# Paired attention in a two-layer decoder kernel: where the second double's bias, eight projections and the division stand in their engines' order

## The chip, the cores and the metric

The kernel runs on the 8 NeuronCores of one Trainium2 chip. Each core computes one sequence of the batch of 8; nothing is exchanged between cores. The metric is the device time of the slowest core, in microseconds (us).

## What is computed

Two decoder layers over 2,048 tokens of width 1,024. A layer is a mixer (a gated linear attention group and a dilated softmax attention group side by side), a squared-ReLU MLP, and a gated per-layer input. The change touches only the dilated attention, 8 heads of 64, three patterns of dilation 1, 4 and 16, each a causal band of 128 strided keys:

```python
def dilated_branch(q, k, v, rel_bias, dil):
    ...
    logits = jnp.einsum('bnqrhe,bnkrhe->bnrhqk', qs, kb) * (E ** -0.5)
    ...
    logits = jnp.where(valid[None, :, None, None], logits + bias, NEG)
    m = jnp.max(logits, axis=-1, keepdims=True)
    e = jnp.exp(logits - m)
    s = jnp.sum(e, axis=-1)
    o = jnp.einsum('bnrhqk,bnkrhe->bnqrhe', e, vb)
    o = o / s.transpose(0, 1, 4, 2, 3)[..., None]
    lse = (m[..., 0] + jnp.log(s)).transpose(0, 1, 4, 2, 3)
...
    wts = jax.nn.softmax(jnp.stack(lses, axis=0), axis=0)
    o_dil = jnp.sum(wts[..., None] * jnp.stack(outs, axis=0), axis=0)
```

The mean weighted by the three log-sums equals one division: the sum of all three patterns' exp-weighted values over the sum of all their exps. The kernel computes that, without the maximum.

## The kernel before

Every engine has its own hand-written instruction order (functions `pe`, `act`, `dve`, `pool`, `sp`), and semaphores tie them. A layer runs front (norm, transposes, V), gla, dilated, out_proj, mlp, ple. The dilated stage is entered near 200 us in the first layer and near 1,109 us in the second.

**Doubles.** The stage treats head pairs 0 to 3, two heads (hh = 0, 1) at once. A pair is 19 doubles of four 128-query blocks (`DOUBLES`): four of kind 4 (dilation 16, chunks c = 0 to 3), then for each chunk kinds 0 and 1 (dilation 1) and 3 and 2 (dilation 4; chunk 0 has no kind 2). So there are 76 doubles a layer, numbered x, and 38 batches, batch b having doubles 2b and 2b + 1. The pairs begin at x = 0, 19, 38 and 57.

**TensorE (L612 to L716).** For a double, `biases(x)` writes the bias table into a buffer of two PSUM banks (4 matmuls, one in each 64x64 quadrant), and `products(x)` adds the 16 products of queries and keys (12 in the first kind 0 of a pair). There are two such buffers, so `biases(x)` waits for the exp of double x - 2. `weighted(x, hh)` multiplies the exps of a double and head by V, four matmuls, and adds into one of three rotating banks (4 to 6); a bank's first writer waits for VectorE to have emptied it (`bank_free`). Before its own weighting, a batch computes the next logits:

```python
if x < NX:
    biases(x)
    biases(x + 1)
    products(x)
    products(x + 1)
weighted(x - 2, 0)
weighted(x - 1, 0)
if b in PROJ_AT:
    project(1 + PROJ_AT.index(b) // 8, PROJ_AT.index(b) % 8)
weighted(x - 2, 1)
weighted(x - 1, 1)
```

`project` computes a quarter of the queries or keys of a later pair in bank 7, 8 matmuls of 512 columns. There are 8 projections a pair for pairs 1, 2 and 3; number (1, 0) is in batch 0, and `PROJ_AT` tells in which batches they are: 0 to 7, 9 to 16, 19 to 26. `products` of the first double of a pair waits until the pair's last projections are copied.

**ScalarE (L1024 to L1050).** One exp of 1,024 columns a double (L1028), into one of four buffers. When a chunk (unit) has ended and its sums are taken, `inverse` makes 1/sum by Ln (L1036) and Exp (L1039). It stands behind the two exps of the batch: the inverse of a unit ending with double e is in the batch of x - 4 or x - 3 = e.

**VectorE (L1353 to L1410).** `taken(x, hh)` empties a bank: for kind 4 a copy into `acc16` (L1372), at the end of a unit two additions, `nums` (L1381) and `sums` (L1384). `project` copies bank 7 to qT or kT (L1359, L1363). `mix` (L1392), called by `behind`, multiplies nums by the inverse into `mixT`; it stands at the head of the batch after that of the inverse. Its order in a batch: mix, taken of head 0, project, taken of head 1.

Unit ends are e = 6, 10, 14, 18 in pair 0, 25, 29, 33, 37 in pair 1, 44, 48, 52, 56 in pair 2 and 63, 67, 71, 75 in pair 3. After the last batch TensorE goes on with out_proj (L741).

Of the kernel before, what the change touches and what calls it, by code (L numbers as in the profile page):

```python
# [90 lines left out]
TARGETS = list(dict.fromkeys(_target(*d) for d in SUMS))  # L91
SLOT = {d: TARGETS.index(_target(*d)) for d in SUMS}
E16_AT = {t: n + 1 for n, t in enumerate(t for t in TARGETS if t[1])}
PROJ_AT = list(range(0, 8)) + list(range(9, 17)) + list(range(19, 27))

# [30 lines left out]
def build(n_layers=DEPTH):  # L128
# [155 lines left out]
    def bank(i):  # L284
        return PP[i // 2][:, (i % 2) * 512:(i % 2) * 512 + 512]
# [60 lines left out]
    def query1(pr, hh, nb):  # L346

        v = queries_of(pr)[64 * hh:64 * hh + 64, (nb // 4) * 512:(nb // 4) * 512 + 512].rearrange("p (r a) -> p r a", a=32)
        return v[:, :, 8 * (nb % 4):8 * (nb % 4) + 8]
# [5 lines left out]
    def query16(pr, hh, rho):  # L355

        v = queries_of(pr)[64 * hh:64 * hh + 64, :].rearrange("p (c q) -> p c q", c=4)
        return v[:, :, 32 * rho:32 * rho + 32]
# [16 lines left out]
    def pe():  # L375
# [220 lines left out]
        def dilated(l):  # L596
# [15 lines left out]
            def biases(x):  # L612
                g = l * NX + x
                pr, j = x // NDB, x % NDB
                if g >= 2:
                    nc.tensor.wait_ge(a_exp, g - 1)
                if x == 0:
                    nc.tensor.wait_ge(a_q0, (l + 1) * 4)
                    nc.tensor.wait_ge(v_k0, (l + 1) * 4)
                    nc.tensor.wait_ge(d_bias, 16 * (l + 1))  # L620

                    nc.tensor.wait_ge(v_att, (l + 1) * 16)
                    nc.tensor.wait_ge(v_orn, l * 16 + 14)
                elif x == 1:
                    nc.tensor.wait_ge(a_oln, (l + 1) * 16)
                    nc.tensor.wait_ge(v_orn, l * 16 + 15)
                c, kind = DOUBLES[j]
                lo = 128 if (kind == 0 and c == 0) else 0
                for kh in range(2):
                    for hh in range(2):  # L630
                        rows = slice(64 * hh, 64 * hh + 64)
                        nc.tensor.matmul(bank(2 * (g % 2) + hh)[64 * kh:64 * kh + 64, lo:512], lhsT=ident[rows, rows],  # L632
                                         rhs=biasM[rows, kind, pr, kh, :].unsqueeze(1).to_broadcast([64, (512 - lo) // 128, 128]),
                                         start=True, stop=False, skip_group_check=True)

            def products(x):
                g = l * NX + x
                pr, j = x // NDB, x % NDB
                if pr > 0 and j == 0:
                    nc.tensor.wait_ge(v_dq, (l * 3 + pr) * 4)  # L640
                    nc.tensor.wait_ge(v_dk, (l * 3 + pr) * 4)
                c, kind = DOUBLES[j]
                for i in range(1 if (kind == 0 and c == 0) else 0, 4):

                    for hh in range(2):
                        if kind == 4:
                            pattern, kb, qs = 2, RES16[4 * c + i], query16(pr, hh, 4 * c + i)
                        elif kind < 2:
                            pattern, kb, qs = 0, 4 * c + i - 1 + kind, query1(pr, hh, 4 * c + i)
                        else:  # L650
                            pattern, kb, qs = 1, 4 * (c - 3 + kind) + i, query4(pr, hh, c, i)
                        ks = keys_of(pr, hh, pattern, kb)
                        for kh in range(2):
                            ins = nc.tensor.matmul(bank(2 * (g % 2) + hh)[64 * kh:64 * kh + 64, i * 128:(i + 1) * 128],  # L654
                                                   lhsT=ks[:, 64 * kh:64 * kh + 64], rhs=qs, start=False, stop=(i == 3),
                                                   skip_group_check=True)
                ins.then_inc(p_qk, 1)
# [40 lines left out]
            for b in range(NX // 2 + 1):  # L698
                x = 2 * b
                if b == 0:  # L700
                    biases(0)
                    products(0)
                    last_squares(l)
                    project(1, 0)
                    biases(1)
                    products(1)
                    continue
                if x < NX:
                    biases(x)
                    biases(x + 1)  # L710
                    products(x)
                    products(x + 1)
                weighted(x - 2, 0)
                weighted(x - 1, 0)
# [4 lines that stand above are left out]
# [477 lines left out]
    def dve():  # L1196
# [155 lines left out]
        def dilated(l):  # L1352
            def project(pr, j):  # L1353
                b = pr
                tsl = slice((j // 2) * 512, (j // 2 + 1) * 512)
                nc.vector.wait_ge(p_dqk, (l * 4 + pr) * 8 + j + 1)
                src = bank(7)
                if j % 2 == 0:
                    v.tensor_scalar(out=qT[:, b % 2, tsl].rearrange("p (r b a) -> p r b a", b=4, r=4),  # L1359
                                    in0=src.rearrange("p (a b r) -> p r b a", b=4, r=4), scalar1=0.125, scalar2=None,  # L1360
                                    op0=ALU.mult).then_inc(v_dq, 1)
                else:
                    v.tensor_copy(out=kT[:, b % 2, tsl], in_=src).then_inc(v_dk, 1)  # L1363

            def taken(x, hh):

                pr, j = x // NDB, x % NDB
                c, kind = DOUBLES[j]
                tile = bank(4 + SLOT[x, hh] % 3)
                if kind == 4:  # L1370
                    nc.vector.wait_ge(p_pv, 2 * l * NX + PV_AT[x, hh])
                    v.tensor_copy(out=acc16[pr % 2][:, hh, c * 512:(c + 1) * 512], in_=tile).then_inc(v_e16, 1)  # L1372
                elif _unit_ends(c, kind):
                    up = slice(64 * hh, 64 * hh + 64)
                    sp_ = slice(64 * (1 - hh), 64 * (1 - hh) + 64)
                    k = (l * 4 + pr) * 4 + c
                    nc.vector.wait_ge(p_pv, 2 * l * NX + PV_AT[x, hh])
                    nc.vector.wait_ge(v_e16, (l * 4 + pr) * 8 + 8)
                    if k >= 2:
                        nc.vector.wait_ge(v_amix, k - 1)  # L1380
                    v.tensor_tensor(out=nums[up, c % 2, :].rearrange("p (s a) -> p s a", s=16),  # L1381
                                    in0=tile[up, :].rearrange("p (s a) -> p s a", s=16),
                                    in1=by_unit(acc16[pr % 2][up, hh, :], c), op=ALU.add).then_inc(v_num, 1)
                    v.tensor_tensor(out=sums[up, c % 2, :].rearrange("p (s a) -> p s a", s=16),  # L1384
                                    in0=tile[sp_, :].rearrange("p (s a) -> p s a", s=16),
                                    in1=by_unit(acc16[pr % 2][sp_, hh, :], c), op=ALU.add).then_inc(v_sum, 1)

            def mix(pr, c):
                k = (l * 4 + pr) * 4 + c
                nc.vector.wait_ge(a_rex, k + 1)  # L1390
                nc.vector.wait_ge(v_num, 2 * k + 2)
                v.tensor_tensor(out=mixT[:, 4 + pr, c * 512:(c + 1) * 512].rearrange("p (a b r) -> p a b r", b=4, r=4),  # L1392
                                in0=nums[:, c % 2, :].rearrange("p (r b a) -> p a b r", b=4, r=4),
                                in1=inv[:, :].rearrange("p (a b r) -> p a b r", b=4, r=4), op=ALU.mult).then_inc(v_amix, 1)

            def behind(x):
                if x >= 0 and x % NDB in CHUNK_END:
                    mix(x // NDB, CHUNK_END.index(x % NDB))

            for b in range(NX // 2 + 3):  # L1400
                x = 2 * b
                behind(x - 6)
                behind(x - 5)
                if 0 < x <= NX:
                    taken(x - 2, 0)
                    taken(x - 1, 0)
                if b in PROJ_AT:
                    project(1 + PROJ_AT.index(b) // 8, PROJ_AT.index(b) % 8)
                if 0 < x <= NX:
                    taken(x - 2, 1)  # L1410
                    taken(x - 1, 1)
# [292 lines left out]
```

## Time and profile before

| | us |
|---|---|
| median of 3 runs | 1839.39 (lowest 1838.99) |
| profiled execution | 1839.02 |
| its span, slowest core (core 3) | 1838.0 |
| spans of all cores | 1827.3 to 1838.0 |
| TensorE busy (matmul) | 1752.1, 95% |
| VectorE busy | 891.9, 49% |
| ScalarE busy | 889.1, 48% |

The profiled execution is 0.4 us from the median. Its span runs from the first to the last instruction of core 3; 1.0 us lie around it. The mean granted clock of the cores is 0.992 to 0.996 of full speed. In a row of the timeline, the first number is the start, the second how long the merged instructions took, and the bracket how long the engine had been idle before and what ended that.

### The profile page before, as it was taken

Reading aid. Unit: us, or ns where it says so; the run is one execution under the profiler, and the core shown is the slowest. Engines: PE = TensorE matmul, PEld = TensorE weight load, DVE = VectorE, ACT = ScalarE, POOL = GpSimd, SP = SyncE. Lnnn points to the kernel's source line nnn. Section 1 sums busy time; section 2 is a strip of 40 time slices with the busy share of each in tenths; the row PEclk is TensorE's granted clock in tenths of the full one; section 3 lists DMA queues with packets and bytes.
Section 4 is the critical chain, followed back from the end, with each engine's and each line's share of the span. In section 5 each row is a group of like instructions: output and inputs, shape, how many; then the busy total and the mean of one; then the engine's idle time right before and its main releaser. Section 6 shows DMA issues by size and latency. Waiting matters only on the chain.

```text
span 1838.0 us, 33380 instructions; the slowest of 8 cores (1827.3 to 1838.0 us)
## 1 busy us (share of the span) xinstructions
PE 1752.1 (95%) x12208; PEld 876.5 (48%) x12208; DVE 891.9 (49%) x1197; ACT 889.1 (48%) x1464; POOL 107.2 (6%) x118
## 2 busy tenths in 40 slices
PE   5999998899999999999999999989999999999998
PEld 2444565544444444444444455655444444444443
DVE  4557766684330055204675576766733202550075
ACT  6457676775511144115664586667655012440063
POOL 3000000000000000001020000000000000001000
PEclk9999999999999999999999999999999999999999
DMA  9803424724444544665854042375054445446565
GB/s 228 149 1 47 105 54 94 163 85 74 76 69 70 87 73 69 97 110 91 218 129 86 1 99 53 90 117 187 14 88 72 69 71 90 70 71 110 95 144 165
DMA packets 190109, 173.91 MB, mean 95 GB/s; under 512 B 89088, under 2 KB 175360, under 8 KB 189696
## 3 DMA queue, kind: packets, MB, share of 16 engines
q0 software_dynamic: 89776, 94.08, 33.6%
q1 hardware_dynamic: 100176, 77.69, 14.8%
q8 instruction: 103, 1.69, 0.4%
q14 instruction: 54, 0.44, 0.1%
HBM read 234.38 MB, written 23.07 MB: 140 GB/s over the span
## 4 chain that ended last, share of the span: by engine, by line
PE 83%; DVE 5%; ACT 5%; issue 4%; DMA 2%; ACTq 0%; DVEq 0%; SPq 0%; POOL 0%; POOLq 0%
PE pp L371 39%; PE pp L798 23%; PE pp L741 5%; PE pp L608 4%; PE pp L693 3%; PE pp L654 2%; PE pp L632 2%; PE pp L570 1%; DVE tmp L1439 1%; PE pp L553 1%; ACT ebf L1028 1%; DMA wbV<-w_in 1%; DVE h L1442 1%; PE pp L724 1%; DVE sums L1384 1%
## 5 line engine op out<-in xcount | busy, mean ns | idle before, releaser
L1454 DVE SCALAR_TENSOR_TENSOR hidT<-pp,sqr 128x512 bf16<-128x512 f32 x256 | 173.9, 690 | 413.8 <-ACT sqr L1115 413.8
L1115 ACT ACTIVATE sqr<-pp 128x512 f32<-128x512 f32 x256 | 150.7, 595 | 219.8 <-PE pp L371 189.8
L1134 ACT COPY fbuf<-pp 128x512 f32<-128x512 f32 x64 | 37.2, 581 | 388.2 <-PE pp L798 388.2
L798 PE MATMUL pp<-wbA,hidT 128*128 128x512 bf16 x1024 | 224.9, 379 | 0.0
L798 PE MATMUL pp<-wbB,hidT 128*128 128x512 bf16 x1024 | 223.6, 379 | 0.0
L371 PE MATMUL pp<-x2T,wbA 128*128 128x512 bf16 x1024 | 223.6, 379 | 0.0
L371 PE MATMUL pp<-x2T,wbB 128*128 128x512 bf16 x1024 | 223.6, 379 | 0.0
L1028 ACT ACTIVATE ebf<-pp 128x1024 bf16<-128x1024 f32 (+1 forms) x152 | 145.9, 1009 | 92.8 <-PE pp L654 91.4
L798 PEld LDWEIGHTS pp<-wbB,hidT 128*128 128x128 bf16 x1024 | 100.2, 98 | 120.8
L371 PEld LDWEIGHTS pp<-x2T,wbA 128*128 128x128 bf16 x1024 | 100.2, 98 | 120.8
L371 PEld LDWEIGHTS pp<-x2T,wbB 128*128 128x128 bf16 x1024 | 100.2, 98 | 120.8
L798 PEld LDWEIGHTS pp<-wbA,hidT 128*128 128x128 bf16 x1024 | 99.7, 98 | 118.5
L1439 DVE SCALAR_TENSOR_TENSOR tmp<-fbuf,rstd,gbc 128x1024 f32<-128x1024 f32 x32 | 41.1, 1284 | 214.6 <-ACT rstd L1151 195.6
L371 PE MATMUL pp<-wgt,hT 128*128 128x512 bf16 x512 | 115.7, 379 | 3.6 <-ACT sgm L1179 2.1
L693 PE MATMUL pp<-ebf,Vn 128*128 128x128 bf16 x1200 | 94.8, 225 | 19.9 <-DVE sums L1384 14.2
L741 PE MATMUL pp<-wout,mixT 128*128 128x512 bf16 x512 | 113.4, 379 | 0.0
L693 PEld LDWEIGHTS pp<-ebf,Vn 128*128 128x128 bf16 x1200 | 74.9, 100 | 40.6 <-issue 24.6
L371 PEld LDWEIGHTS pp<-wgt,hT 128*128 128x128 bf16 x512 | 49.9, 98 | 64.7 <-issue 5.2
L741 PEld LDWEIGHTS pp<-wout,mixT 128*128 128x128 bf16 x512 | 49.3, 98 | 56.2
L371 PE MATMUL pp<-wbV,xnT 128*128 128x512 bf16 x256 | 63.6, 397 | 2.8 <-DMA wbV<-w_in 2.8
L1179 ACT ACTIVATE sgm<-pp 128x512 f32<-128x512 f32 x64 | 37.7, 597 | 50.6 <-PE pp L371 41.3
L632 PE MATMUL pp<-biasM,ident_sb 64*64 64x512 bf16 (+1 forms) x608 | 52.2, 400 | 10.3 <-ACT ebf L1028 8.4
(150 smaller groups left out, 2233.1 us busy)
## 6 DMA issues: line engine op xcount, KB each, us to landing
h<-x SPq DMA_DIRECT2D x32, 512.0 KB, 12.1
wbA<-w_mlp_in POOLq DMA_DIRECT2D x16, 1024.0 KB, 8.6
wbB<-w_mlp_in POOLq DMA_DIRECT2D x16, 1024.0 KB, 8.6
wbA<-w_mlp_out POOLq DMA_DIRECT2D x16, 1024.0 KB, 8.2
wbB<-w_mlp_out POOLq DMA_DIRECT2D x16, 1024.0 KB, 8.3
Vn<-v_natural SPq DMA_DIRECT2D x16, 768.0 KB, 5.4
h_between<-h SPq DMA_DIRECT2D x16, 512.0 KB, 3.3
h<-h_between SPq DMA_DIRECT2D x16, 512.0 KB, 13.8
```

Source lines behind the costliest of these rows:

```text
L371: ins = nc.tensor.matmul(ps, lhsT=lhs_list[i], rhs=rhs_list[i], start=(i == 0), stop=(i == n - 1))
L608: ins = nc.tensor.matmul(bank(7), lhsT=wbs[j % 2][:, dc, pr * 128:(pr + 1) * 128], rhs=xnT[:, dc, tsl], start=(dc == 0), stop=(dc == 7), s ...
L632: nc.tensor.matmul(bank(2 * (g % 2) + hh)[64 * kh:64 * kh + 64, lo:512], lhsT=ident[rows, rows], rhs=biasM[rows, kind, pr, kh, :].unsqueez ...
L693: ins = nc.tensor.matmul(oc, lhsT=vt, rhs=ebf[:, (l * NX + x) % NE, hh * 512 + i * 128:hh * 512 + (i + 1) * 128], start=first, stop=(i == ...
L741: ins = nc.tensor.matmul(PP[t % 3][:, nb_ * 512:(nb_ + 1) * 512], lhsT=mixT[:, kc, t * 128:(t + 1) * 128], rhs=wout[:, kc, nb_ * 512:(nb_ ...
L798: ins = nc.tensor.matmul(bank(OB[tt]), lhsT=hidT[:, blk * 8 + fc, tt * 128:(tt + 1) * 128], rhs=wb[:, fc, :], start=(blk == 0 and fc == 0) ...
L1028: act_(out=ebf[:, g % NE, :].rearrange("p (h q) -> p h q", h=2)[:, :, lo:512], in_=PP[g % 2][:, :].rearrange("p (h q) -> p h q", h=2)[:, : ...
L1115: act_(out=sqr[:, q % 2, :], in_=bank(HB[q % 4]), func=AF.Square).then_inc(a_hsq, 1)
L1134: nc.scalar.copy(out=fbuf[:, tt, ch * 512:(ch + 1) * 512], in_=bank(OB[tt])).then_inc(a_fb, 1)
L1179: act_(out=sgm[:, t % 2, nb_, :], in_=bank((t % 2) * 2 + nb_), func=AF.Sigmoid).then_inc(a_sg, 1)
L1439: v.scalar_tensor_tensor(out=tmp4[:, :], in0=fbuf[:, i % 8, :], scalar=rstd[:, i % 8:i % 8 + 1], in1=gbc[:, 0, :], op0=ALU.mult, op1=ALU.m ...
L1454: v.scalar_tensor_tensor(out=hidT[:, fb * 4 + q // 2, (q % 2) * 512:(q % 2 + 1) * 512], in0=bank(HB[q % 4]), scalar=0.0, in1=sqr[:, q % 2, ...
```

## The change

Three things change, all in the dilated stage, in both layers.

1. TensorE: in a batch, `products(x)` comes ahead of `biases(x + 1)`, so double x has its logits complete before the wait for the exp of double x - 1.
2. `PROJ_AT`: the eighth projection of pair 1 moves from batch 7 to batch 8. Those of pair 3 move from batches 19 to 26 to batches 20 to 27. On TensorE and on VectorE alike. The first double of pair 1 (x = 19) is in batch 9 and that of pair 3 (x = 57) in batch 28, so in both cases the last projection is now in the batch just before, and `products` of that double waits behind the projection's copy on VectorE.
3. VectorE: `behind` (the mix) moves from the head of the batch to behind the takes of head 0 and the projection's copy, ahead of the takes of head 1.

No instruction is added or removed; no buffer changes.

```diff
-PROJ_AT = list(range(0, 8)) + list(range(9, 17)) + list(range(19, 27))
+PROJ_AT = list(range(0, 7)) + [8] + list(range(9, 17)) + list(range(20, 28))
...
                 if x < NX:
                     biases(x)
+                    products(x)
                     biases(x + 1)
-                    products(x)
                     products(x + 1)
                 weighted(x - 2, 0)
                 weighted(x - 1, 0)
...
             for b in range(NX // 2 + 3):
                 x = 2 * b
-                behind(x - 6)
-                behind(x - 5)
                 if 0 < x <= NX:
                     taken(x - 2, 0)
                     taken(x - 1, 0)
                 if b in PROJ_AT:
                     project(1 + PROJ_AT.index(b) // 8, PROJ_AT.index(b) % 8)
+                behind(x - 6)
+                behind(x - 5)
                 if 0 < x <= NX:
                     taken(x - 2, 1)
                     taken(x - 1, 1)
```

## Rows read from the trace of the kernel before

**Rows 1.** Page, busy time of each engine and its share of the span.
```profile
PE 1752.1 (95%) x12208; PEld 876.5 (48%) x12208; DVE 891.9 (49%) x1197; ACT 889.1 (48%) x1464; POOL 107.2 (6%) x118
```

**Rows 2.** Timeline, core 3, batch 4: start, length, engine, work, [idle before].
```profile
217.60 0.63 PE L632 MATMUL pp<-biasM,ident_sb 64*64 64x512 bf16 x8
...
218.06 0.63 PE L654 MATMUL pp<-q0T,k0T 64*64 64x128 bf16 x32
218.62 1.94 ACT L1028 ACTIVATE ebf<-pp 128x1024 bf16<-128x1024 f32 x2 [1.68 <-PE pp L654]
...
219.08 1.89 PE L608 MATMUL pp<-xnT,wbA 128*128 128x512 bf16 x8
...
221.35 0.63 PE L632 MATMUL pp<-biasM,ident_sb 64*64 64x512 bf16 x8
```

**Rows 3.** Timeline, core 3, batch 1, layer 0.
```profile
206.36 0.41 PE L632 MATMUL pp<-biasM,ident_sb 64*64 64x512 bf16 x4 [0.74 <-ACT ebf L1028]
...
207.60 0.62 PE L693 MATMUL pp<-ebf,Vn 128*128 128x128 bf16 x8
```

**Rows 4.** Timeline, core 3, batch 8 (no projection) and the start of batch 9.
```profile
232.75 0.63 PE L632 MATMUL pp<-biasM,ident_sb 64*64 64x512 bf16 x8
...
233.85 1.04 DVE L1392 TENSOR_TENSOR mixT<-nums,inv 128x512 bf16<-128x512 f32 x1 [0.68 <-ACT inv L1039]
234.80 0.69 DVE L1381 TENSOR_TENSOR nums<-pp,acc 64x512 f32<-64x512 f32 x1
235.52 0.69 DVE L1384 TENSOR_TENSOR sums<-pp,acc 64x512 f32<-64x512 f32 x1
...
236.36 0.38 PE L693 MATMUL pp<-ebf,Vn 128*128 128x128 bf16 x4 [1.75 <-DVE sums L1384]
...
236.67 0.63 PE L632 MATMUL pp<-biasM,ident_sb 64*64 64x512 bf16 x8
```

**Rows 5.** Timeline, core 3, end of batch 10, batch 11, start of batch 12.
```profile
244.82 0.68 DVE L1363 CAST kT<-pp 128x512 bf16<-128x512 f32 x1
...
244.85 0.57 PE L632 MATMUL pp<-biasM,ident_sb 64*64 64x512 bf16 x8
...
246.26 0.68 DVE L1384 TENSOR_TENSOR sums<-pp,acc 64x512 f32<-64x512 f32 x1
...
247.09 0.61 PE L693 MATMUL pp<-ebf,Vn 128*128 128x128 bf16 x8 [1.07 <-DVE sums L1384]
...
249.80 0.14 PEld L632 LDWEIGHTS pp<-biasM,ident_sb 64*64 64x64 bf16 x8
```

**Rows 6.** Timeline, core 3, batches 17 to 20 (starts of 17 and 21, ScalarE in 19).
```profile
268.43 0.63 PE L632 MATMUL pp<-biasM,ident_sb 64*64 64x512 bf16 x8
...
274.16 1.12 ACT L1036 ACTIVATE inv<-sums 128x512 f32<-128x512 f32 x1
...
275.91 1.92 ACT L1028 ACTIVATE ebf<-pp 128x1024 bf16<-128x1024 f32 x2
...
282.74 0.57 PE L632 MATMUL pp<-biasM,ident_sb 64*64 64x384 bf16 x8
```

**Rows 7.** Timeline, core 3, batch 33, a batch without projection or unit end.
```profile
330.98 0.41 PE L632 MATMUL pp<-biasM,ident_sb 64*64 64x512 bf16 x4 [0.51 <-ACT ebf L1028]
...
331.79 1.94 ACT L1028 ACTIVATE ebf<-pp 128x1024 bf16<-128x1024 f32 x2 [0.96 <-PE pp L654]
```

**Rows 8.** Windows (busy and count by engine, PEclk): tail, batches 30 and 31, core 0's batch 9.
```profile
313.41:349.78 36.37, 26.78 (x573) 20.77 (x571) 20.84 (x30) 26.29 (x29) 0.00 (x0) 0.91 0.78 117
...
1224.81:1232.51 7.70, 6.72 (x108) 4.96 (x106) 7.04 (x11) 5.27 (x6) 0.00 (x0) 0.58 1.15 158
...
236.00:240.00 4.00, 4.00 (x54) 2.47 (x47) 0.62 (x1) 3.24 (x4) 0.00 (x0) 0.61 0.01 4
```

**Rows 9.** Timeline, core 3, out_proj behind the dilated stage, layer 0.
```profile
349.78 17.43 PE L741 MATMUL pp<-wout,mixT 128*128 128x512 bf16 x80
...
360.45 1.02 ACT L1066 ACTIVATE junk<-pp 128x1024 bf16<-128x1024 f32 x1 [0.53 <-PE pp L741]
```

## The prediction

> **What bounds the kernel now.** I read the page first, for the busy shares: TensorE has work for 95% of the span, VectorE and ScalarE for half of it [rows 1]. So outside its gaps only TensorE's own work counts, and an edit that adds or removes none can gain only in the gaps. Then the timeline of the dilated stage, batch by batch. The reader is to see three regimes.
>
> Batches with a projection are mostly bound by TensorE. Batch 4 runs from 217.60 to 221.35 without a gap: eight biases 0.46 us, 32 products, 16 weightings and a projection, whose 8 matmuls take 1.73 us (1.89 less the overlap of the last). ScalarE waits for TensorE in it [rows 2].
>
> Some batches wait for a bank. In batch 8, which has no projection, TensorE stands 1.75 us until `sums` of a head 0 is done. VectorE had begun its mix first, after waiting for the inverse, and the take came behind it [rows 4]. Batch 11 waits 1.07 us for a `sums` of a head 1, issued in batch 10 behind the projection's copy [rows 5].
>
> The tail (batches 28 to the end) has no projections. It takes 36.4 us, of which TensorE is busy 26.8 and ScalarE 26.3 [rows 8]. Here exps and TensorE take turns: the second bias waits 0.51 us for an exp, and then both doubles' products have to be made before ScalarE, idle for 0.96 us, gets the next exp [rows 7]. Last I looked at where the stage hands over: out_proj's first tiles run without a gap and ScalarE waits for the third [rows 9], so what the stage ends earlier, the kernel ends earlier.
>
> **Part 1, products ahead of the second bias.** Nothing is added. The order has two more turns between bias and products in a batch. Between eight biases and the products there is no gap now: 0.46 us is two times 0.216 (one projection matmul's 512 columns) and 0.03 [rows 2]. So I price a turn at 0. Its upper bound is 0.09 us, what is left over between the work of one batch and the next, where the tile shape changes: 2 turns in some 24 TensorE-bound batches, in two layers, is 9 us. I take 0 because the shape stays the same here, and keep the 9 us for the range. Below nothing is excluded, as no work goes.
> In TensorE-bound batches double x is ready 0.22 us earlier for a ScalarE that isn't awaited: worth 0. In batch 1 half of the 1.02 us from products to weighting (206.57 to 207.60, 0.21 behind the bias of [rows 3]) is no longer behind the wait: **-0.5 us**. In the tail see below.
>
> **Parts 2 and 3 up to batch 11.** With the takes of head 0 first, the bank for the last weighting of batches 6, 25 and 27 is free in time; each then runs as batch 4 does. Batch 8, the same kind with a larger stall, took 3.92 [rows 4] against 3.75 [rows 2]; for these three I take 0.17 each: **-0.5 us**. Batch 27 gets its projection for nothing.
> Batches 7 to 11, counted from the start of 7. Batch 7 loses 1.73 us of projection: start of 8 at 2.0. ScalarE now runs late: batch 7's exps begin at 0.8, 0.92 us apart, and the inverse of unit 10 takes it from 2.9 to 4.7 (1.75 us from inverse to next exp, 274.16 to 275.91 [rows 6]). The second bias of batch 8 waits 0.4 us for an exp, then the projection fills the place of the stall; start of 9 at 6.2, against 7.7 before. Batch 9 waits 0.2 us for the exps behind that inverse: start of 10 at 10.3, of 11 at 14.4. So far 1.4 us gained. Now the cost. In batch 10 the mix (0.95 us to the next instruction, 233.85 to 234.80 [rows 4]) used to run before VectorE had anything to take; now it runs behind the projection's copy, and what comes behind is the head 1 `sums` for which batch 11 waits [rows 5]. That `sums` is 0.9 us later, TensorE's stall about 2.0 instead of 1.07, batch 11 5.85 instead of 4.95. Net for the five batches **-0.6 us** (20.2 against 20.8). The copy on which `products(19)` now waits is through 0.3 us before it is wanted; with the cover gone the price would be its 0.69 us. For `products(57)` cover is 0.1 us, and a miss costs as little.
>
> **Batches 17 to 20** take 14.3 us, from 268.43 to 282.74 [rows 6], with two projections. One goes (1.73). But the mix now stands between the takes of batch 17, the inverse of unit 33 starts 5.7 us after the start of 17 as it does now (274.16), its exps come at 7.5, and batch 20's first bias waits for them from 7.0 to 8.7. Start of 21 at 13.1: **-1.2 us**, 0.5 less than the projection.
>
> **Tail.** It gets no projection and keeps all its work. I went through it with the same durations (exp 0.92 apart, 1.17 from an exp's start to the bias it lets go, inverse 1.75, mix 0.95, nums and sums 0.72 each, 0.84 from `sums` to its bank). Starts of batches 29 to 37, from that of 28: 2.2, 6.0, 10.4, 13.0, 15.0, 17.4, 19.4, 23.1, 25.1; out_proj at 30.0. Before it is 36.4. Batch 29 gains 1.5 (take ahead of mix), batches 33 to 37 gain 0.5 to 1 each where ScalarE no longer idles; batch 30 loses 0.5 to the late takes. In the 36.4 there are about 2 us of TensorE gaps that nothing in the trace explains, and a clock of 0.91 [rows 8]; their like will be there again, so I put 31.5 for 30.0: **-4.9 us**. Bounds: ScalarE's 26.3 busy us can't be undercut, so at most -9; at least 0, if banks and not exps set the pace.
>
> **Clock.** After the stall of batch 8 core 0 ran its batch 9 at a clock of 0.61 over 4 us [rows 8]: 1.6 us lost at the half level. Batches 30 and 31 run at 0.58 behind a stall of two us. Batch 8's stall goes, but the longer one of batch 11 (2.0) and the new one of batch 20 (1.7) stand in front of TensorE-bound work. I count 0.75 of such losses a layer: **+1.2 us**.
> The Trainium skill speaks against the change here: Perfetto Trace Analysis, section Matmul Optimizations, says that the engine's power follows its use, so matmuls should run back to back. By that rule, taking filler out of batches 7 and 19 costs clock; the trace agrees for core 0. If it held for each of the two stalls on the slowest core, the sum would be -9 instead of -13.
>
> **Sum.** A layer: -0.5 - 0.5 - 0.6 - 1.2 - 4.9 + 1.2 = -6.5 us; two layers -13. The profiled execution took 1839.0 (span 1838.0 and 1.0 around it), 0.4 below the median: **1826 us**. Wout's load on POOL's queue waits for the last projection and starts a batch later, with some 30 us left before its use: nothing.
>
> **Rivals.**
> *The tail gains more* (0.17): TensorE is always ahead and ScalarE runs nearly through. The 26.3 us busy [rows 8] speak for it; the banks, which head 1's late takes still hold, against. Tail 27.5: 4 us a layer more, 1818.
> *The tail gains little* (0.17): banks and inverses hold it, as in batches 29 to 31 now, and the earlier logits only wait elsewhere. Tail 35: 3.5 us a layer less, 1833.
> *The clock takes a part* (0.16): TensorE falls to the half level behind both stalls in both layers on the slowest core, and in the tail once more: 4 x 1.6 less the 2.4 counted, and 1.6 in the tail, 1832. For it, core 0 and batches 30 and 31 [rows 8]; against, core 3 took the same 1.75 us stall and then batch 9 at full pace.
> *The mix is in the way (slower)* (0.08): head 1's takes come 0.95 us later at 32 unit ends, and each reaches TensorE, through a bank or an inverse. Price 30 us, less 2 counted: 1854. It makes the kernel slower once more than 14 of the 32 come through. For it: batch 11. Against: inside a pair a bank freed by head 1 is asked for two batches later.
> *No effect* is not a case of its own: batch 7 loses its projection whatever happens.
>
> **Numbers.** My forecast holds with chance 0.42, own range 1821 to 1831. The range 1816 to 1838 adds the small-gain and clock cases, most of the large gain, and half of the bound on the turns; it leaves out the slower case and the far end of the gain. A measurement of this kernel can tell about 2% from no change, 37 us. Faster by that needs every bound at its far end (0.01); slower by that needs the slower case and the turns together (0.02); within it 0.97.
>
> **What would show it.** In the changed profile: batch 7 near 2.0 us and 8 near 4.1, without a wait for `sums`; batch 11 longer, near 5.9, its wait for `sums` near 2 us; batch 19 near 2.4 and 20 near 6; batches 2 to 5 unchanged (a turn costs nothing); ScalarE's waits for products in the tail under half; the tail near 31. The prediction is wrong if batches 2 to 5 are longer by 0.1 or more, if the tail stays over 34, or if half-clock stretches stand in batches 11 and 20 on most cores.

## The result: 5.7 us faster instead of 13, and the profile after

| | before | after |
|---|---|---|
| median | 1840.73 us | 1834.93 us |
| ratio of the times, 95% interval | | 0.9969, 0.9958 to 0.998 |
| profiled execution: span of the slowest core | 1838.0 (core 3) | 1832.1 (core 0) |
| spans of all cores | 1827.3 to 1838.0 | 1821.6 to 1832.1 |

The change gains 0.31%, or 5.7 us of 1840.73. The forecast was 1826, 13 us down; its range of 1816 to 1838 holds the result, its likeliest case (1821 to 1831) doesn't. In some runs the cores of one die show a lower granted clock and take longer; the ratios leave these runs out and the medians, that of e9 below above all, don't, so where the two differ the ratio counts.

The page of the kernel after: span, busy times (for [rows 1]), DMA queues and the chain of work that ended last.

```profile
span 1832.1 us, 33185 instructions; the slowest of 8 cores (1821.6 to 1832.1 us)
...
PE 1739.9 (95%) x12013; PEld 877.7 (48%) x12208; DVE 893.6 (49%) x1197; ACT 891.1 (49%) x1464; POOL 107.2 (6%) x118
...
q0 software_dynamic: 89776, 94.08, 34.8%
...
q8 instruction: 103, 1.69, 0.4%
...
PE 85%; DVE 5%; issue 4%; ACT 4%; DMA 2%; ACTq 0%; DVEq 0%; SPq 0%; POOL 0%; POOLq 0%
```

TensorE's lower busy time is no saving: 195 of its matmul records are missing (12,013 of 12,208). The queue named q8 will matter below: 103 packets, 1.69 MB, so 16 KB each. (In the shares of the DMA engines a packet counts where it starts, so over a short stretch they can pass 100%.)

To see where the time went I took the start of each batch's first bias, on all eight cores in both layers, and averaged the 16 distances (single batches, in the text, are medians of the 16). A layer, in us:

| stretch | before | after | difference | forecast |
|---|---|---|---|---|
| batch 1 | 5.14 | 4.66 | -0.5 | -0.5 |
| batches 2 to 5 | 14.8 | 14.8 | 0.0 | 0 |
| batches 6, 25, 27 | 11.7 | 11.2 | -0.5 | -0.5 |
| batches 7 to 11 | 20.98 | 21.73 | +0.75 | -0.6, and the clock's +1.2 |
| batches 17 to 20 | 14.29 | 13.23 | -1.1 | -1.2 |
| tail, 28 to out_proj | 35.7 | 34.6 | -1.1 | -4.9 |
| whole stage | 144.84 | 141.89 | -2.95 | -6.5 |

Two layers make -5.9, close to the measured -5.7. The -0.6 that the table leaves out is mostly one batch: in layer 0 of the kernel before, batch 23 holds a TensorE gap of 1.3 to 2.4 us on three cores, of the kind that is looked at below, with half clock behind it on two of them; after, that batch is longer than usual by 0.5 us at most. Outside the stage nothing moved (1544 us in both). The large miss is the tail. (Half clock means the lower of the two levels of the granted clock, 1.2 instead of 2.4 GHz.)

The timeline of the kernel after, core 0: batches 7 and 8 ([rows 4]), then 11 ([rows 5]); columns as in [rows 2].

```profile
227.15 0.41 PE L632 MATMUL pp<-biasM,ident_sb 64*64 64x512 bf16 x4
...
229.16 0.41 PE L632 MATMUL pp<-biasM,ident_sb 64*64 64x512 bf16 x4
...
230.05 0.41 PE L632 MATMUL pp<-biasM,ident_sb 64*64 64x512 bf16 x4 [0.25 <-ACT ebf L1028]
...
233.35 0.41 PE L632 MATMUL pp<-biasM,ident_sb 64*64 64x512 bf16 x4
...
241.73 0.68 DVE L1363 CAST kT<-pp 128x512 bf16<-128x512 f32 x1
...
241.76 0.41 PE L632 MATMUL pp<-biasM,ident_sb 64*64 64x512 bf16 x4
...
242.44 1.04 DVE L1392 TENSOR_TENSOR mixT<-nums,inv 128x512 bf16<-128x512 f32 x1
...
244.24 0.69 DVE L1384 TENSOR_TENSOR sums<-pp,acc 64x512 f32<-64x512 f32 x1
...
245.07 0.61 PE L693 MATMUL pp<-ebf,Vn 128*128 128x128 bf16 x8 [2.15 <-DVE sums L1384]
...
247.79 0.41 PE L632 MATMUL pp<-biasM,ident_sb 64*64 64x512 bf16 x4
```

Batch 7 takes 2.01 us, batch 8 takes 4.19 and has lost its stall of 1.75 (what is left is a wait of 0.25 for an exp). In batch 11 VectorE goes copy, mix, nums, sums, and TensorE waits 2.15 us for that `sums`. The batch takes 6.03.

Core 3, batches 17 to 21 (for [rows 6]).

```profile
265.87 0.41 PE L632 MATMUL pp<-biasM,ident_sb 64*64 64x512 bf16 x4
...
269.18 1.05 DVE L1392 TENSOR_TENSOR mixT<-nums,inv 128x512 bf16<-128x512 f32 x1
...
271.82 1.09 ACT L1036 ACTIVATE inv<-sums 128x512 f32<-128x512 f32 x1 [0.95 <-DVE sums L1384]
...
274.69 0.41 PE L632 MATMUL pp<-biasM,ident_sb 64*64 64x512 bf16 x4 [1.64 <-ACT ebf L1028]
...
279.09 0.36 PE L632 MATMUL pp<-biasM,ident_sb 64*64 64x384 bf16 x4
```

The mix ends just before the `nums` and `sums` that the inverse waits for; the inverse starts 5.95 us after batch 17, the first bias of batch 20 waits 1.64, and batch 21 starts at 13.22. The forecast had 5.7, 1.7 and 13.1.

Windows (busy and count by engine, then PEclk, DMA share, GB/s) of core 3: both tails (the first answers to [rows 8]) and batch 11 of layer 1.

```profile
305.57:337.81 32.24, 24.96 (x572) 19.95 (x571) 22.83 (x32) 25.81 (x28) 3.51 (x4) 0.95 0.95 133
1202.83:1237.31 34.48, 26.21 (x573) 21.08 (x572) 23.19 (x33) 26.70 (x29) 3.50 (x4) 0.90 0.82 125
...
1139.00:1145.03 6.03, 3.88 (x64) 2.64 (x62) 5.23 (x9) 3.46 (x4) 0.00 (x0) 1.00 0.91 245
```

And of core 0: its tail and its batch 11 of layer 1.

```profile
1210.11:1248.21 38.10, 28.13 (x572) 22.14 (x572) 23.43 (x33) 26.49 (x29) 3.51 (x4) 0.87 0.80 113
1144.60:1152.30 7.70, 5.45 (x62) 3.16 (x62) 5.32 (x9) 3.45 (x4) 0.00 (x0) 0.78 0.84 191
```

The same tail takes 32.24 us on one core and 38.10 on another. Batch 11 takes 6.03 at full clock or 7.70 at a mean of 0.78; it is over 7 in 11 of the 16 cases, and 4.95 to 5.04 in all 16 before. In the tails POOL is now busy for 3.5 us, where it was 0 [rows 8]. It is issuing weight loads, two for out_proj and two for the MLP. They wait for the last projection (L608), which is now a batch later. Core 3, layer 0, before (its tail starts at 313.41), then after (305.57).

```profile
309.67 1.75 POOL L1541 DMA_DIRECT2D wout<-w_out  x2 [160.88 <-PE pp L608]
311.40 0.89 POOL L1558 DMA_DIRECT2D wbA<-w_mlp_in  x1
...
305.74 1.76 POOL L1541 DMA_DIRECT2D wout<-w_out  x2 [158.68 <-PE pp L608]
307.47 0.90 POOL L1558 DMA_DIRECT2D wbA<-w_mlp_in  x1
```

The data are on their way during the tail in both kernels. Only their start has moved, from just ahead of the tail to just inside it.

One stall of the new tail has a releaser. In batch 30 TensorE waits for a `sums` that comes behind the mix; core 3, layer 0, after.

```profile
314.68 1.91 PE L693 MATMUL pp<-ebf,Vn 128*128 128x128 bf16 x16 [1.64 <-DVE sums L1384]
```

It is 1.63 to 1.68 us in all 16 cases, and in all 16 half clock follows in batches 30 and 31, which take 4.79 and 3.66 us.

Where a slow tail loses its time: TensorE's timeline in batch 34 of layer 1, core 3, after.

```profile
1221.90 0.41 PE L632 MATMUL pp<-biasM,ident_sb 64*64 64x512 bf16 x4
...
1222.58 0.25 PE L654 MATMUL pp<-qT,kT 64*64 64x128 bf16 x4
...
1225.62 0.36 PE L654 MATMUL pp<-qT,kT 64*64 64x128 bf16 x12 [2.79 <-issue]
...
1226.14 1.02 ACT L1028 ACTIVATE ebf<-pp 128x1024 bf16<-128x1024 f32 x1 [1.09 <-PE pp L654]
...
1226.94 0.64 PE L632 MATMUL pp<-biasM,ident_sb 64*64 64x512 bf16 x4
```

TensorE stops after 4 of the 16 products and stands for 2.79 us, and the releaser is "issue": no engine, no semaphore. The DMA view of the same core, from 1223.2 to 1224.3 us (packets, MB, share of 16 engines), is this.

```profile
q0 software_dynamic: 130, 0.13, 105.3%
q8 instruction: 1, 0.02, 5.3%
```

One 16 KB packet of the queue called instruction comes inside the gap, while POOL's loads (q0) have all 16 DMA engines full. In the records that packet runs from 1223.27 for 0.94 us, and TensorE resumes 1.4 us after its end. The same place in the kernel before, core 3, has a gap too.

```profile
1241.70 0.36 PE L654 MATMUL pp<-qT,kT 64*64 64x128 bf16 x12 [2.01 <-issue]
```

Such gaps stand at a few fixed places of TensorE's program, 119 or 120 matmuls apart, the same in both kernels: in layer 1 mostly this one, among the products of batch 34, with 0.6 to 2.3 us before and 2.4 to 4.4 us after, over the cores, and sometimes one in batch 32; in layer 0 mostly in the weightings of batches 33, 35 or 37. How long a gap is follows from when its packet comes: the tails of the twelve kernels of this document have 181 such gaps over 0.5 us, and TensorE resumes 0.95 to 1.60 us after the end of a 16 KB packet in every one (1.22 to 1.60 in all but two).

### The profile page after: what moved, and what is told of

Read it like the earlier page. It is cut to its first block, busy times and chain, and to the rows that moved or that the text cites. A ratio compares the mean times of both kernels' runs of the same rounds, so it can differ in the third digit from the quotient of the medians.

```text
span 1832.1 us, 33185 instructions; the slowest of 8 cores (1821.6 to 1832.1 us)
## 1 busy us (share of the span) xinstructions
PE 1739.9 (95%) x12013; PEld 877.7 (48%) x12208; DVE 893.6 (49%) x1197; ACT 891.1 (49%) x1464; POOL 107.2 (6%) x118
## 3 DMA queue, kind: packets, MB, share of 16 engines
q0 software_dynamic: 89776, 94.08, 34.8%
q8 instruction: 103, 1.69, 0.4%
## 4 chain that ended last, share of the span: by engine, by line
PE 85%; DVE 5%; issue 4%; ACT 4%; DMA 2%; ACTq 0%; DVEq 0%; SPq 0%; POOL 0%; POOLq 0%
PE pp L371 40%; PE pp L798 23%; PE pp L741 4%; PE pp L608 4%; PE pp L693 3%; PE pp L632 2%; PE pp L654 2%; PE pp L570 1%; DVE tmp L1439 1%; PE pp L553 1%; DMA wbV<-w_in 1%; ACT ebf L1028 1%; DVE h L1442 1%; PE pp L724 1%; PE pp L403 1%
## 5 line engine op out<-in xcount | busy, mean ns | idle before, releaser
L632 PE MATMUL pp<-biasM,ident_sb 64*64 64x512 bf16 (+1 forms) x608 | 62.4, 399 | 11.0 <-ACT ebf L1028 7.9
L1381 DVE TENSOR_TENSOR nums<-pp,acc 64x512 f32<-64x512 f32 x64 | 44.1, 689 | 48.3 <-PE pp L693 46.9
```

## The experiments

Two theories were open. *Banks and order*: the tail, and batch 11, lose to the late mix, which holds up head 1's takes; without it the forecast gain is there. *Instructions*: in the tail the chain of waits is as short as forecast, but TensorE stands where a block of its instructions is late, because the MLP's weight loads keep the DMA engines full.

### The parts alone

**e1_order**: part 1 alone, on the kernel before.

```diff
                     biases(x)
-                    biases(x + 1)
                     products(x)
+                    biases(x + 1)
                     products(x + 1)
```

> The kernel before with part 1 alone (products of x ahead of the second bias); nothing is left out. My step: batch 1 goes from 5.11 to 4.63 us, batches 2 to 5 stay (3.65, 3.63, 3.74, 3.74), batch 11 stays at 4.95 without a half clock, batch 18 falls from 2.90 to 2.5. In the tail, the mix still stands at the head, so batch 29 stays at 5.4 and banks hold the rest: 1 to 2 us a layer less. Sum: 3 to 5 us faster than before. Rival one (the order brings the whole 5.8 us): 5 us or more, with batches 7 to 11 and 17 to 20 unchanged but for batch 18. Rival two (turns between bias and products cost): batches 2 to 5 each longer by 0.1 us or more.

Measured: ratio 0.995 (0.9932 to 0.9968), about 9 us faster, more than the 3 to 5 expected and at least as much as all three parts together (the intervals overlap; the stage takes 141.0 us, against 141.9 with all three). Batches 2 to 5 keep their lengths (3.65, 3.63, 3.74, 3.74), so the turns cost nothing. Batch 6 falls from 3.91 to 3.74 and batch 25 from 3.92 to 3.74 without part 3: with the first logits earlier the bank is free in time anyway. Batches 7 to 11 take 20.45, batches 17 to 20 take 12.69 with *two* projections, where no gain but in batch 18 was expected, and the tail 34.4. The weight loads stand where they were, and yet the gaps without a releaser add up to 3.0 us a tail, as in the changed kernel, against 1.6 before.

**e2_proj**: part 2 alone.

```diff
-PROJ_AT = list(range(0, 8)) + list(range(9, 17)) + list(range(19, 27))
+PROJ_AT = list(range(0, 7)) + [8] + list(range(9, 17)) + list(range(20, 28))
```

> The kernel before with part 2 alone (the eighth projection of pair 1 in batch 8, pair 3 in batches 20 to 27). My step: batch 7 at 2.0 us; batch 8 between 4.2 and 5.0, as its mix still waits at the head for an inverse that now comes later against TensorE; batch 11 stays at 4.95 and keeps full clock; batches 17 to 20 lose 1 us or less; batch 27 takes its projection for nothing (3.9). The tail unchanged. Sum 2 to 4 us faster. Rival: the projections alone bring nothing, since VectorE's mix at the head hands the time back in batches 8 and 20: within 1 us of before.

Measured: ratio 1.0005 (0.9995 to 1.0015), so no gain, where 2 to 4 us were expected. Batch 7 drops to 2.20, batch 8 rises to 5.48: the projection doesn't fill the stall, since the late `sums` behind it are still waited for. Batches 17 to 20 take 13.50 instead of 14.29. With the loads a batch later and the tail not shortened, its gaps add up to 2.2 us.

**e3_mix**: part 3 alone.

```diff
-                behind(x - 6)
-                behind(x - 5)
                 if 0 < x <= NX:
                     taken(x - 2, 0)
                     taken(x - 1, 0)
                 if b in PROJ_AT:
                     project(1 + PROJ_AT.index(b) // 8, PROJ_AT.index(b) % 8)
+                behind(x - 6)
+                behind(x - 5)
```

> The kernel before with part 3 alone (the mix behind the projection's copy). If the late sums of head 1 are what lengthens batch 11, batch 11 goes from 4.95 to 5.9 or 6.0, and to 7.6 where the clock falls to its half level behind the stall, on most cores, with batches 7 to 10 no longer than before; batches 6, 25 and 27 fall to 3.74. In the tail batch 29 gains 1 to 1.5 and batch 30 loses 0.9. Sum: the same to 3 us slower than before. Rival: batch 11 is longer only because batch 7 lost its projection and ScalarE is late; then it stays at 4.95 here.

Measured: ratio 1.0011 (0.9999 to 1.0023). Batch 8 gains (3.91 to 3.53), 25 and 27 gain 0.2 to 0.4, batch 29 gains 0.8; batch 11 goes to 6.02 with a stall of 2.14 on core 0 (5 of 16 cases over 7 us, not most), batch 30 to 4.97. The sum of 2 us slower is within what was expected.

**e4_mix_head**: the changed kernel with part 3 undone (parts 1 and 2).

> The changed kernel with part 3 undone (mix at the head, parts 1 and 2 kept). Part 3 alone lengthened batch 11 from 4.95 to 6.0 us, without a half clock. If the mix is the whole cause of batch 11, it is at 4.95 here and batches 7 to 11 take 20.8 us or less; batch 8, whose projection's copy stands behind the wait for a late inverse, is the price: 5.0 to 5.5 instead of 4.2. Batch 29 is back above 5. In sum, if parts 2 and 3 together bring nothing beyond part 1 (1832 us), this one lies within 3 us of part 1 alone; if part 3 is what costs, it is 2 us or more faster than the changed kernel.

Measured: ratio 0.9955 (0.9938 to 0.9972). Batches 7 to 11 take 20.47 and 17 to 20 take 12.16, against 21.73 and 13.23 with the mix moved; the stage takes 140.11 against 141.89. The intervals of the two ratios overlap, so the times alone don't tell this kernel from the changed one; the batches do.

**e5_mix_last**: the changed kernel with the mix behind the takes of head 1.

```diff
-                behind(x - 6)
-                behind(x - 5)
                 if 0 < x <= NX:
                     taken(x - 2, 1)
                     taken(x - 1, 1)
+                behind(x - 6)
+                behind(x - 5)
```

> The changed kernel with the mix behind the takes of head 1, at the end of VectorE's batch. If the mix between the copy and the takes of head 1 causes the longer stall and its half clock, batch 11 is back at 4.9 to 5.1 on all cores and layers (6.0 to 7.7 in the changed kernel) and batch 30 goes from 4.8 to 3.9; the sum is 3 to 6 us faster than the changed kernel, 1829 to 1832 us. If instead the clock falls anyway (a stall of a bit over 1 us is enough), batch 11 is at 6.6. If what shortens batch 30 is handed back behind a gap of TensorE in batches 34 and 35 in which nothing shown is waited for, the tail from batch 28 to out_proj stays at its 33 and 36 us and the gain is 3 us or less.

Measured: ratio 0.9963 (0.9951 to 0.9975), the same as the changed kernel, not 3 to 6 us faster. The timeline of core 0, batch 11, shows that it does what it should.

```profile
241.93 0.41 PE L632 MATMUL pp<-biasM,ident_sb 64*64 64x512 bf16 x4
...
243.33 0.68 DVE L1384 TENSOR_TENSOR sums<-pp,acc 64x512 f32<-64x512 f32 x1
...
244.16 0.61 PE L693 MATMUL pp<-ebf,Vn 128*128 128x128 bf16 x8 [1.07 <-DVE sums L1384]
...
244.65 1.03 DVE L1392 TENSOR_TENSOR mixT<-nums,inv 128x512 bf16<-128x512 f32 x1
...
246.88 0.41 PE L632 MATMUL pp<-biasM,ident_sb 64*64 64x512 bf16 x4
```

The mix stands behind the `sums`, the stall is 1.07 again, the batch 4.95 in all 16 cases, never at half clock; batches 28 to 31 take 0.8 us less. Yet the tail as a whole takes 35.4, because its TensorE gaps without a releaser add up to 4.7 us a layer, where they were 2.9. So the order theory explains batch 11, and in the tail only what batches 30 and 31 lose. That left the instructions.

### The weight loads moved

**e6_late_loads**: the changed kernel; POOL starts the MLP's weight loads only when VectorE has finished the eighth of out_proj's row tiles. The loads for out_proj stay.

```diff
                 wb = wbs[i % 2]
+                if i == 0:
+                    nc.gpsimd.wait_ge(v_est, l * 32 + 8)
                 if i >= 2:
```

> The changed kernel, in which POOL issues the MLP's first two weight loads (1 MB each in bf16, 2 MB read each) only when VectorE has taken eight tiles of out_proj, about 35 us later than now and still some 25 us ahead of their first use; wout's two loads stay where they are. Nothing is left out. Theory (the tail's gains are handed back in TensorE gaps behind an instruction-queue packet that comes late, because the weight loads fill the 16 DMA engines): the gaps of 1 to 4.7 us without a wait in batches 32 to 37 shrink to under 1 us in sum, the tail from batch 28 on falls from a mean of 33.1 and 36.1 us to about 31 in both layers, and the kernel is 5 to 8 us faster than the changed one, 1826 to 1830 us. Rival (the gaps come from TensorE's own rate through its instructions, not from the loads): tails and gaps stay. Rival two (the late loads meet out_proj's own loads or come too late for the MLP): the gain is lost behind the stage.

**e7_before_late_loads**: the same two lines on the kernel before.

> The kernel before with the same late loads. Theory: its tail has 1 to 1.5 us of such gaps a layer (means 35.1 and 36.2 us against 34.2 without), so it gains 1 to 3 us only, 1836 to 1839 us; the distance between this and the changed kernel with late loads is then 8 to 10 us instead of 5.8, most of it in batches 28 to 37. Rival: both gain the same 5 to 8 us, and the loads have nothing to do with how little the change brought in the tail.

Measured: 0.9942 (0.9924 to 0.996) for e6, 0.9988 (0.9978 to 0.9998) for e7. By these ratios the later loads bring 5 us in the changed kernel (the intervals of e6 and of the change overlap by a hair; the two stages together take 5.3 us less) and 2 in the one before. Tails in windows, core 3, and its batch 34 of layer 1 in the last line, e6:

```profile
307.67:339.20 31.53, 24.75 (x573) 19.81 (x572) 23.12 (x33) 26.57 (x29) 1.76 (x2) 0.95 0.48 69
1211.76:1243.74 31.98, 25.05 (x572) 20.12 (x571) 23.19 (x33) 26.52 (x29) 1.75 (x2) 0.95 0.43 69
...
1230.83:1234.11 3.28, 2.29 (x59) 1.73 (x57) 1.12 (x3) 3.08 (x5) 0.00 (x0) 1.00 0.00 0
```

And the timeline of that batch.

```profile
1231.51 0.25 PE L654 MATMUL pp<-qT,kT 64*64 64x128 bf16 x4
...
1232.07 0.36 PE L654 MATMUL pp<-qT,kT 64*64 64x128 bf16 x12 [0.32 <-issue]
```

The same 4 products, the same break after them, now 0.32 us instead of 2.79, and batch 34 takes 3.28 instead of 5.04. The tails' DMA share fell from 0.95 and 0.82 to 0.48 and 0.43. Over the 16 cases:

| | tail | of it TensorE gaps without a wait | at half clock |
|---|---|---|---|
| before | 35.7 | 1.6 | 6.2 |
| before, late loads (e7) | 34.8 | 0 | 5.6 |
| after | 34.6 | 2.9 | 6.4 |
| after, late loads (e6) | 32.1 | 0.2 | 4.2 |

Without the gaps the change is worth 2.6 us a tail; with them it is worth 1.1.

**e8_mix_last_late** (e5 with the late loads) and **e9_order_late** (part 1 alone with them):

> The changed kernel with the mix at the end of VectorE's batch and the late loads. With the mix last alone, batches 28 to 31 took 13.7 instead of 14.5 us and batches 32 to 37 gave all of it back (20.8 and 22.7 against 18.6 and 21.5). Theory: without the gaps batches 32 to 37 take about 17, the tail 30 to 31; 1823 to 1828 us, the fastest so far. Rival: batches 32 to 37 stay above 20, so something other than the loads holds TensorE there.

> The kernel before with part 1 alone and the late loads. Part 1 alone took 9 us off (1832 against 1841). Theory: its tail of 34.1 and 34.8 us, with batch 29 still at 5.2 and the mix at the head, falls to 32 to 33; 1826 to 1829 us. It tells what parts 2 and 3 are worth without the gaps: if e8 and e6 are not faster than this one, parts 2 and 3 bring nothing even in a tail without gaps.

Measured: 0.9925 (0.9909 to 0.994) for e8 and 0.9925 (0.9904 to 0.9946) for e9 (its lowest time is 1826.15 us). With the loads out of the way, e8 against e6 makes 0.0017 or 3 us for the mix at the end of the batch, but the intervals overlap; the stages (137.7 against 139.3 us) agree. Part 1 alone is again as good as all that was added to it: its tail takes 32.2 us, where that of e6 takes 32.1.

### A version from the findings

**e10_chosen**: part 1; the projection of batch 7 in batch 8, those of pair 3 left where they were; the mix last in the batch, except in batches 15 to 24, where it stays at the head; late loads.

```diff
-PROJ_AT = list(range(0, 8)) + list(range(9, 17)) + list(range(19, 27))
+PROJ_AT = list(range(0, 7)) + [8] + list(range(9, 17)) + list(range(19, 27))
...
-                behind(x - 6)
-                behind(x - 5)
+                if 15 <= b < 25:
+                    behind(x - 6)
+                    behind(x - 5)
...
                     taken(x - 1, 1)
+                if not 15 <= b < 25:
+                    behind(x - 6)
+                    behind(x - 5)
```

> Put together from what the runs showed: part 1, the eighth projection of pair 1 in batch 8, pair 3's projections where they were, the mix last in VectorE's batch except in batches 15 to 24 where it stays at the head, and the late weight loads. Batches 7 to 11 as with the mix last (19.5 us against 20.5 with part 1 alone), 17 to 20 as with part 1 alone (12.7 with two projections), tail 31 to 32: 136 to 137 us a stage against 144.8 before. 1820 to 1826 us, faster than every kernel so far. Rival: the half clock comes back behind batch 8 or 29 and takes 1.6 us in each stage; then it is no faster than the 1826 us of part 1 with late loads.

Measured: median 1823.32 against 1840.82, ratio 0.9899 (0.9882 to 0.9916): 18.6 us, three times the change's gain. (The intervals of e8 and e9 overlap this one by a little.) Windows of core 3: tail of layer 1, batch 11 of layer 1.

```profile
1203.90:1235.17 31.27, 24.78 (x573) 20.17 (x571) 22.23 (x32) 26.16 (x29) 0.00 (x0) 0.95 0.43 69
1141.57:1146.52 4.95, 3.87 (x62) 2.63 (x60) 4.86 (x9) 2.82 (x3) 0.00 (x0) 1.00 0.80 198
```

Batches 7 to 11 take 19.5, batches 17 to 20 take 12.7, the tail 30.9, with 0.1 us of gaps on average; the stage takes 136.0 against 144.8 before and 138.5 in e9.

## Why the prediction missed

**The step that failed is the tail, "so I put 31.5 for 30.0: -4.9 us".** Measured -1.1. Two things in it were wrong. The walk gave a tail of 30.0 at full clock, and the tail without gaps takes 32.1. And of the gaps the prediction says "their like will be there again", and they grew. The 1.5 between 30.0 and 31.5 stands for gaps and clock, so the sum sets 30.0 against an old tail of 34.9. The kernels with late loads (e6 and e7) have hardly a gap, and against them the miss of 3.8 us a layer splits so:

- *The walk was short*, 2.1 us: 32.1 instead of 30.0. Of it 1.4 are in batches 30 and 31, at 4.8 and 3.6 us instead of 4.4 and 2.6. Most of it is put down to the clock, by comparison and not by a run of its own: half clock follows batch 30's stall in all 16 cases, and in e5 and e10 (mix at the end) the cases where the clock held there have 4.42 and, but for one, 2.62 us, which is what was walked. The rest is 0.2 in batches 28 and 29 and 0.6 in batches 32 to 37, where the walk is further off in single batches (34 takes 3.3 instead of 2.0, 37 takes 3.6 instead of 4.9) and its errors cancel in part.
- *The gaps grew*, 1.6 us: they cost 0.9 us a tail before (35.7 less 34.8) and 2.5 after (34.6 less 32.1), with what the clock did behind them. The prediction had seen the POOL queue move ("Wout's load ... starts a batch later ...: nothing") and asked only whether the load would be in time. It is. What counted was which stretch of TensorE's work the loads fall on. Both changes to that raise the gaps by themselves: the shorter tail with the loads where they were (e1, from 1.6 to 3.0 us of gaps) and the later loads under the old tail (e2, 2.2 us). In the changed kernel core 3's DMA share is 0.95 and 0.82, where it was 0.78 and 0.77.
- *The base*, 0.1 us: the old tail without gaps takes 34.8, where 34.9 was set. That this fits is in part luck: the 36.4 are one core and layer, with a gap of 2.6 us in them, and the mean is 35.7.

The prediction's own sign of being wrong, a tail over 34, came up.

The mechanism of part 1 was right: ScalarE's waits for products on core 3 fell from 10.5 to 5.1 us in layer 0, under half as forecast, and from 11.0 to 6.5 in layer 1, not quite. That of part 3 was half right: batch 29 gained 1.4 (1.5 forecast), but batch 30 lost 0.9 (0.5 forecast), and e9, in which batch 29 still takes 5.3, has the same tail as e6. So the term was mis-sized, in the clock behind the late `sums` and in gaps that were held constant and weren't.

The other terms, in the prediction's order:

- *Turns at 0*: right, batches 2 to 5 in every kernel with part 1.
- *Batch 1, -0.5*: right, -0.48.
- *Banks in 6, 25 and 27, -0.5*: the size is right, -0.52. The reason was incomplete: part 1 alone brings all of it (e1), and so does part 3 alone (e3).
- *Batches 7 to 11, -0.6 at full clock*: too large, -0.2. Where the clock held, batch 7 takes 2.01 (2.0 forecast), 8 4.19 (4.2), 9 4.30 (4.1), 10 4.11 (4.1) and 11 6.02 (5.85), 20.6 together against 20.8 before. Batch 11's stall is 2.15 (2.0). The mix in front of head 1's `sums` is its cause: moved behind them (e5), the stall is 1.07 and the batch 4.95.
- *Clock, +1.2*: of the right kind and size. In batch 11 half clock came in 11 of 16 cases at 1.6 us each, 1.1 a layer; behind batch 8, where it had come in 2 of 16, it is gone (-0.2). Batch 20's stall of 1.64 in front of TensorE-bound work brought none in this kernel: batch 20 takes 4.40 on average in both layers and batch 21 takes 3.66. The tail's time at half clock stayed at 6.2 and 6.4 us. With the clock, batches 7 to 11 came out at +0.75 where +0.6 was forecast, which is closer than the parts are: a gain too small and a loss too small make up for each other. By the rule of the Trainium skill quoted in the prediction (Perfetto Trace Analysis, section Matmul Optimizations: matmuls back to back) the stalls should cost clock; the trace agrees for batch 11's and not for batch 20's, though in e5 half clock came in batch 20 in 6 of 16 cases. It does not agree that taking filler out of batches 7 and 19 costs clock: e4 takes it out too, and none of its 16 cases has half clock before the tail.
- *Batches 17 to 20, -1.2*: right, -1.06, with the inverse, the wait and the end within 0.3 us of where they were walked. (The prediction counts the wait to batch 20; the batches here begin behind it, so 19 is longer and 20 shorter than it says.)

Of the rivals, *the tail gains little* named the time (1833, a tail of 35) and a part of the cause: it had banks and inverses hold the tail, and the bank of batch 30 does, with the half clock behind it. But with the loads moved the same banks allow 32.1. The bound of -9 on the tail's gain doesn't follow from its reason, since 36.4 less ScalarE's 26.3 is 10.1; nothing hangs on it. *The mix is in the way* was true in batch 11 and in the inverse of batch 19, about 1.3 and 1.1 us a layer (e4: 20.47 and 12.16, against 21.73 and 13.23), the half clock included, not at all 32 unit ends.

One more thing the prediction didn't see: it added the parts up as if they were independent. Part 1 alone gives 9 us; parts 2 and 3 on top give nothing that the times can show, and in batches 7 to 20 they cost. They remove waits that part 1 has already shortened, and bring new ones in batches 11, 20 and 30.

## What to carry to other kernels

A gap that no semaphore explains is a cost with a cause of its own: see which DMA queue has a packet in it and what fills the engines at that time, before calling it constant. When a stretch gets shorter, ask what transfers it now lies under, and keep bulk loads off stretches of many short matmuls if they aren't due; here two lines that delay a load were worth 5 us, nearly as much as the change. A stall is to be priced with the clock behind it, also in a stretch that other waits shape. And measure the parts of a change singly: one part of three brought all of it.

## What the hardware showed that was not expected

**A block of instructions can come late.** TensorE stood 2.4 to 4.4 us in the middle of 16 products, at the same place of its program on each core; on core 3 with a 16 KB packet of the instruction queue inside the gap and the 16 DMA engines at a share of 105% for weight loads. With the loads moved, that break is 0.32 us there, and the gaps of a tail add up to 0.2 us on average instead of 2.9. The intervention shows that the loads cause the gaps. That TensorE stands for the packet is read from the records and not from an intervention: in all 181 gaps it resumes 0.95 to 1.60 us after a packet's end. The packet itself takes 0.89 to 1.24 us in nine gaps of ten; what varies is mostly when it starts, and why it starts late stays open. The Trainium skill, Runtime: NRT & Kernel Launch, section Instruction fetch mechanics, says that instructions are refilled in blocks of 16 KiB by the engine's own DMA queue and that crossing a block's border is mostly hidden. The trace agrees on the block (all 103 packets are 16 KB); on the cost it agrees only where the DMA engines have room.

**The same stall falls on either side of the clock.** Batch 11's stall of about 2.1 us was followed by half clock in 11 of 16 cases after, 9 of 16 in e6 and 5 of 16 in e3; a stall of 1.07 us there in none of 16 (before, e5 and e10 alike). The half level costs 1.6 us a time, more than the 1.07 us by which the stall itself had grown. Batch 20's stall of 1.45 to 1.72 us was followed by it in none of 16 cases after, 1 in e6, 6 in e5 and 8 in e8.
